# The first mixing tile's gate panel ahead of its spatial product, and the sample's normalised rows in four column parts

## The chip, the cores and the metric

The kernel runs on one core of one Trainium2 chip. The metric is the device time of one execution in microseconds (us). One execution was also profiled; its trace gives every instruction's start and length on each engine: TensorE (PE; PEld is its weight load), VectorE (DVE), ScalarE (ACT), GpSimd (POOL) and SyncE (SP), whose queue issues the DMAs.

## The reference, cut to what matters

A two-layer decoder step for 512 prompt tokens and 8 x 4 sample tokens, which share the weights. The change lies in layer 0, a gMLP mixer: three projections u, v and gate of the normalised input, a layer norm over v, a causal 128 x 128 product over positions within each of 8 groups, and the product of the three. The normalised v rows of the sample tokens are an output too.

```python
def layer_norm(x, g, b):
    x32 = x.astype(jnp.float32)
    mu = jnp.mean(x32, axis=-1, keepdims=True)
    xc = x32 - mu
    y = xc * lax.rsqrt(jnp.mean(xc * xc, axis=-1, keepdims=True) + EPS)
    return (y * g.astype(jnp.float32) + b.astype(jnp.float32)).astype(x.dtype)

def chunk_gmlp(xn, w_in, ln_g, ln_b, w_s, b_s, w_out):
    b_, t, _ = xn.shape
    u, v, gate = jnp.split(xn @ w_in, 3, axis=-1)
    v = layer_norm(v, ln_g, ln_b)
    c = min(CHUNK, t)
    causal = jnp.tril(jnp.ones((c, c), dtype=bool))
    ws = jnp.where(causal[None], w_s[:, :c, :c], 0.0)
    vc = v.reshape(b_, t // c, c, N_GROUPS_A, GROUP_A)
    s = jnp.einsum('gts,bnsgc->bntgc', ws, vc) + b_s[:, :c].T[None, None, :, :, None]
    s = s.reshape(b_, t, E_A)
    y = (u * s * jax.nn.silu(gate)) @ w_out
    return y, v
```

D_MODEL is 1024, E_A 2048, CHUNK 128, N_GROUPS_A 8.

## The kernel before, in words

All tokens, 512 + 32 = 544 columns, go through the layers together, with features on the partitions. A weight matrix is read in panels of 1024 x 128. One panel gives one tile of 128 features: `gemm` on TensorE makes 48 matmuls (8 slices of the depth, three products of high and low parts for full fp32 precision, two halves of 272 columns) into one of two accumulators `acc0` and `acc1`, taken in turn. The engines run queues of their own, written out by hand with semaphores and with hardware loops (`repeat`); the order in each engine's function is the order of execution.

A panel passes four steps: SyncE loads it into `raw` (four slots), ScalarE makes the high part `w_hi` (`split_next`, line 837), VectorE the low part `w_lo` (line 1589), TensorE multiplies. ScalarE and VectorE are AHEAD = 3 panels ahead of TensorE.

Layer 0 has first 16 value tiles (v), each transposed back to rows into `v_nat` with statistics taken by VectorE. When the last is in, VectorE closes the statistics (`normed`), ScalarE takes a root, VectorE finishes it (`normed` again). Then come 16 mixing tiles in two halves of eight. Each has an up product (u panel), a spatial product (lines 1271 and 1273: four matmuls for the prompt and one for the sample, in plain fp32) and a gate product (g panel), in this order on TensorE:

- ScalarE, `mix_tile`: two `split_next`, SiLU on the gate tile (line 931), `normalise` for the next tile (five activations into `vhat`, line 920), the copy of the finished tile to `act_hi` (line 935). `normalise(0, 0)` for the first tile stands ahead of the loop, and ahead of that one activation of 32 x 2048 into `v_out`, the sample's rows (line 911).
- VectorE, `mixed_tiles`: a `w_lo`, the up tile out of the accumulator into `u_r` (line 1781), `bs_ln` (line 1785), the spatial product out of `zb` and `ob` into `s_t` (lines 1790 and 1792), a `w_lo`, the gate tile out of the accumulator into `g_r` (line 1798), the low part `act_lo` (line 1615).
- GpSimd, `mix`: `u_r` times `s_t` (line 745), then times the gate (line 748). Ahead of its loop it multiplies `v_out` by the layer norm's gain (line 734) and adds its offset (line 736), 32 x 2048 each.

A spatial product waits for its `vhat` (`vh_made`), a product for its panel's `w_lo` (`lo_made`) and for the accumulator's last reader (`acc_read`). SyncE stores `v_out` behind the first half's output panels, after `vout_done`.

Of the kernel before, what the change touches and what calls it, by code (L numbers as in the profile page):

```python
# [21 lines left out]
F32 = mybir.dt.float32  # L22
# [3 lines left out]
ACT = mybir.ActivationFunctionType  # L26
ALU = mybir.AluOpType

P = 128
SLOTS = 4  # L30
# [41 lines left out]

def build(nc, x_prompt, x_sample, cache_k, cache_v, page_table, p_prompt, p_sample, g_norm, w_in_a, ln_v_g,
# [14 lines left out]
    QB = TP // P  # L88
# [39 lines left out]
    with ExitStack() as ctx:  # L128
# [6 lines left out]
        def size(shape):  # L135
            n = 4
            for s in shape[1:]:
                n *= s
            return n + (-n) % 32

        def place(name, shape, dt=F32, at=None):
            where = top[0] if at is None else at[0]
            t = nc.alloc_sbuf_tensor_at(name, shape, dt, offset=where)
            if at is None:
                top[0] += size(shape)
            else:
                at[0] += size(shape)
            return t
# [57 lines left out]

        at = [x1_base]
        vt = place("vt", [P, 2, T], F32, at)
        ws_nat = place("ws_nat", [P, NG, P], F32, at)
        params = place("params", [N_COL, P], F32, at)  # L210
        lng_bc = place("lng_bc", [NS, E_A], F32, at)
        lnb_bc = place("lnb_bc", [NS, E_A], F32, at)
        assert at[0] <= at_x1[0]

# [102 lines left out]
        def wait_apart(eng, semaphore, value):  # L317


            if isinstance(value, int):  # L320
                if value > 0:
                    eng.wait_ge(semaphore, value)
                return
            value = eng.to_reg(value)
            eng.wait_ge(const_set, N_CONST)
            eng.wait_ge(semaphore, value)
# [125 lines left out]
        def sl(n):  # L452
            return slice(n, n + 1) if isinstance(n, int) else bass.ds(n, 1)
# [16 lines left out]
        def _(sp):  # L470
# [46 lines left out]
            for hf in range(HALF):  # L517
                with repeat(sp, N_UG // SLOTS, (panel, SLOTS)) as i:
                    for k in range(SLOTS):
                        at0 = hf * D + (k // 2) * P + (k % 2) * 2 * E_A  # L520
                        load(w_in_a_v[:, :, bass.ds(i * (2 * P) + at0, P)])
                if hf == HALF - 1:
                    for n in range(KT):
                        if n == AHEAD:

                            sp.wait_ge(vh_made, N_AV)
                            embed_inputs(0)
                        load(w_out_a_v[hf][:, :, n * P:(n + 1) * P])
                    continue
                with repeat(sp, KT // SLOTS, (panel, SLOTS)) as i:  # L530
                    for k in range(SLOTS):
                        load(w_out_a_v[hf][:, :, bass.ds(i * (SLOTS * P) + k * P, P)])
                if hf == 0:

                    sp.wait_ge(vout_done, 1)
                    sp.dma_start(chunk_v_sample[0].rearrange("b q e -> (b q) e"), v_out[:, :]).then_inc(out_done, 16)

            def embed_panels(layer):
# [82 lines left out]
        def _(pool):  # L621
# [108 lines left out]
                .then_inc(bs_ready, 1)  # L730


            pool.wait_ge(vout_step, 1)
            pool.tensor_tensor(v_out[:, :], v_out[:, :], lng_bc[:, :], ALU.mult).then_inc(vout_step, 1)
            pool.wait_ge(vout_step, 2)
            pool.tensor_tensor(v_out[:, :], v_out[:, :], lnb_bc[:, :], ALU.add).then_inc(vout_done, 1)
            ytile = Count()

            def mix(hf):
                def turn():  # L740
                    for k in range(2):
                        ytile.step()

                        pool.wait_ge(s_ready, ytile.now())
                        pool.tensor_tensor(u_r[:, :], u_r[:, :], s_t[:, :], ALU.mult).then_inc(us_done, 1)  # L745
                        pool.wait_ge(us_done, ytile.now())
                        pool.wait_ge(silu_done, ytile.now())
                        pool.tensor_tensor(s_t[:, :], u_r[:, :], g_r[:, :], ALU.mult).then_inc(y_made, 1)

                with repeat(pool, N_UG // SLOTS, (ytile, 2)):  # L750
                    turn()

            mix(0)
# [70 lines left out]
        def _(act):  # L824
# [79 lines left out]
            with repeat(act, N_AV // SLOTS, (panel, SLOTS)):  # L904
                for k in range(SLOTS):
# [2 lines left out]
            act.wait_ge(normed, 1)  # L908
            nc.scalar.activation(ln_s[:, 1, :], ln_s[:, 0, :], ACT.Sqrt).then_inc(rooted, 1)
            act.wait_ge(normed, 2)  # L910
            nc.scalar.activation(v_out[:, :], v_nat[0:NS, QB, :], ACT.Identity, bias=ln_s[0:NS, 3, QB:QB + 1],
                                 scale=ln_s[0:NS, 2, QB:QB + 1]).then_inc(vout_step, 1)
            ytile = Count()

            def normalise(j, k):


                for t in range(TT):
                    n = P if t < QB else NS
                    ins = nc.scalar.activation(vhat[0:n, k, t, :], v_nat[0:n, t, bass.ds(j * P, P)], ACT.Identity,  # L920
                                               bias=ln_s[0:n, 3, t:t + 1], scale=ln_s[0:n, 2, t:t + 1])
                ins.then_inc(vh_made, 1)

            def mix_tile(j, jy, k, last=False):

                ytile.step()
                split_next()
                split_next()
                accs.step(2)
                act.wait_ge(acc_read, accs.now(2))  # L930
                nc.scalar.activation(g_r[:, :], g_r[:, :], ACT.Silu).then_inc(silu_done, 1)  # L931
                if not last:
                    normalise(j + 1, 1 - k)
                wait_apart(act, y_made, ytile.now())
                nc.scalar.activation(act_hi[1][:, bass.ds(jy, 1), :].rearrange("p a t -> p (a t)"), s_t[:, :],  # L935
                                     ACT.Copy).then_inc(x_hi, 1)

            accs.step(ACC_UG - 1 - TT)
            normalise(0, 0)
            for hf in range(HALF):  # L940
                turns = N_UG // SLOTS - (1 if hf == HALF - 1 else 0)
                with repeat(act, turns, (panel, SLOTS), (ytile, 2), (accs, 4)) as i:
                    for k in range(2):
                        mix_tile(i * 2 + (hf * KT + k), i * 2 + k, k)
                if hf == HALF - 1:
                    for k in range(2):
                        mix_tile(HALF * KT - 2 + k, KT - 2 + k, k, k == 1)
                    split_p(0)
                if hf == 0:
                    with repeat(act, KT // SLOTS, (panel, SLOTS), (accs, SLOTS)):  # L950
                        for k in range(SLOTS):
                            split_next()
                            accs.step()
                else:
                    with repeat(act, KT // SLOTS, (panel, SLOTS), (accs, SLOTS)) as i:
                        for k in range(SLOTS):
                            split_x(i * SLOTS + k, 0, g_ple_c[0])
                            split_next()
# [168 lines left out]
        def _(pe):  # L1127
# [137 lines left out]
            def spatial(k, g):  # L1265

                ytile.step()
                pe.wait_ge(vh_made, ytile.now())
                gs = bass.ds(g, 1)
                for c in range(QB):  # L1270
                    pe.matmul(zb[k][:, c * P:(c + 1) * P], vhat[:, k, c, :], ws_t[:, gs, :].rearrange("p a t -> p (a t)"),  # L1271
                              start=True, stop=True)
                pe.matmul(ob[k][:, 0:NS], vhat[0:NS, k, QB, :],
                          ws_ts[:, gs, :, :].rearrange("p a b q -> p (a b q)"), start=True, stop=True)\
                    .then_inc(mixed, 1)

            for hf in range(HALF):
                with repeat(pe, N_UG // SLOTS, (panel, SLOTS), (accs, 4), (ytile, 2)) as i:
                    for k in range(2):
                        gemm(0)  # L1280
                        spatial(k, i + hf * (NG // 2))
                        gemm(0)
                if hf == HALF - 1:
                    turn_p(0)
                with repeat(pe, KT // SLOTS, (panel, SLOTS), (accs, SLOTS)):
                    for k in range(SLOTS):
                        gemm(1, KT * (1 + hf) if k == 0 else None)
# [818 lines left out]
```

## Time and profile before

| | us |
|---|---|
| median of 3 runs | 1105.44 |
| lowest and highest of them | 1104.84 and 1111.07 |
| the profiled execution's own time | 1106.38 |
| its span, first to last instruction | 1104.7 |

The profile is of one execution. Its times count from the first instruction's start. An instruction's row gives its start and its length; a bracket behind it gives the engine's idle time ahead of it and what ended that. PEclk is the clock granted to TensorE as a share of full speed: 1.00 is 2.4 GHz, 0.50 is 1.2 GHz.

### The profile page before, as it was taken

Reading aid. Unit: us, or ns where it says so; the run is one execution under the profiler, and the core shown is the slowest. Engines: PE = TensorE matmul, PEld = TensorE weight load, DVE = VectorE, ACT = ScalarE, POOL = GpSimd, SP = SyncE. Lnnn points to the kernel's source line nnn. Section 1 sums busy time; section 2 is a strip of 40 time slices with the busy share of each in tenths; the row PEclk is TensorE's granted clock in tenths of the full one; section 3 lists DMA queues with packets and bytes.
Section 4 is the critical chain, followed back from the end, with each engine's and each line's share of the span. In section 5 each row is a group of like instructions: output and inputs, shape, how many; then the busy total and the mean of one; then the engine's idle time right before and its main releaser. Section 6 shows DMA issues by size and latency. Waiting matters only on the chain.

```text
span 1104.7 us, 20424 instructions
## 1 busy us (share of the span) xinstructions
PE 1053.6 (95%) x7928; PEld 962.0 (87%) x7928; DVE 587.8 (53%) x883; ACT 419.7 (38%) x686; POOL 228.3 (21%) x198
## 2 busy tenths in 40 slices
PE   6999989999999999999899999999987999899996
PEld 5889979999999999999888888888864766689996
DVE  6544454444244446665576786777566333246634
ACT  5111144442123333332355555555564222222421
POOL 2000042221022223424612212221001000013231
PEclk8999989999999999999999999999999899879998
DMA  9322212223322242322222122121243778703202
GB/s 250 100 77 77 76 39 76 76 76 106 95 77 76 76 127 65 95 78 65 70 77 78 58 64 85 54 83 57 57 164 115 298 289 306 212 20 94 61 1 82
DMA packets 148268, 111.29 MB, mean 101 GB/s; under 512 B 3970, under 2 KB 138258, under 8 KB 148114
## 3 DMA queue, kind: packets, MB, share of 16 engines
q1 hardware_dynamic: 148210, 110.49, 32.4%
q8 instruction: 39, 0.64, 0.2%
q14 instruction: 19, 0.16, 0.0%
HBM read 103.53 MB, written 6.95 MB: 100 GB/s over the span
## 4 chain that ended last, share of the span: by engine, by line
PE 90%; DVE 5%; ACT 3%; issue 1%; DMA 1%; SPq 0%; POOL 0%; DVEq 0%; ACTq 0%; POOLq 0%
PE acc L1146 64%; PE ob_pair L1302 2%; PE ob_pair L1380 2%; PE acc L1442 2%; PE zb L1500 2%; PE acc L1364 1%; PE zb L1271 1%; PE acc L1347 1%; PE acc L1367 1%; PE ob_pair L1456 1%; PE zb L1491 1%; PE ob_pair L1326 1%; PE zb L1347 1%; PE zb L1465 1%; DVE vt L1697 1%
## 5 line engine op out<-in xcount | busy, mean ns | idle before, releaser
L1146 PE MATMUL acc<-act_hi,w_hi 128*128 128x272 f32 x1904 | 402.5, 293 | 9.2 <-DVE act_lo L1618 4.9
L1146 PE MATMUL acc<-act_hi,w_lo 128*128 128x272 f32 x1904 | 395.0, 289 | 0.0
L1146 PE MATMUL acc<-act_lo,w_hi 128*128 128x272 f32 x1904 | 394.7, 289 | 0.0
L1146 PEld LDWEIGHTS acc<-act_hi,w_hi 128*128 128x128 f32 x1904 | 300.8, 189 | 14.2 <-issue 9.6
L1146 PEld LDWEIGHTS acc<-act_lo,w_hi 128*128 128x128 f32 x1904 | 301.1, 190 | 0.0
L1146 PEld LDWEIGHTS acc<-act_hi,w_lo 128*128 128x128 f32 x1904 | 299.2, 190 | 0.0
L837 ACT ACTIVATE w_hi<-raw 128x1024 fp32r<-128x1024 f32 x120 | 125.5, 1051 | 151.8 <-PE acc L1146 146.6
L1589 DVE TENSOR_TENSOR w_lo<-raw,w_hi 128x1024 fp32r<-128x1024 f32 x120 | 156.9, 1308 | 16.4 <-ACT w_hi L837 15.1
L683 POOL TENSOR_TENSOR raw<-raw,cols 128x1024 f32<-128x1024 f32 x32 | 65.5, 2052 | 172.0 <-DMA raw<-in_w_kv_dram 88.8
L745 POOL TENSOR_TENSOR u_r<-u_r,s_t 128x544 f32<-128x544 f32 x16 | 36.3, 2267 | 134.7 <-DVE s_t L1792 134.7
L931 ACT ACTIVATE g_r<-g_r 128x544 f32<-128x544 f32 x16 | 10.6, 660 | 109.6 <-DVE g_r L1798 109.6
L1867 DVE TENSOR_TENSOR soft_hi<-relz,absz 128x128 fp32r<-128x128 f32 (+3 forms) x64 | 42.5, 664 | 1.4 <-ACT absz L1006 1.4
L1798 DVE TENSOR_TENSOR g_r<-acc,rinv 128x544 f32<-128x544 f32 x16 | 11.6, 725 | 57.1 <-PE acc L1146 57.1
L1625 DVE TENSOR_TENSOR h<-acc,h 128x544 f32 x24 | 17.4, 725 | 44.5 <-PE acc L1146 41.6
L714 POOL TENSOR_TENSOR sq_a<-h 128x544 f32<-128x544 f32 x21 | 23.0, 1095 | 86.6 <-DVE h L1841 61.5
L1697 DVE TENSOR_TENSOR vt<-acc,rinv 128x544 f32<-128x544 f32 x16 | 11.6, 724 | 53.5 <-PE acc L1146 53.5
L1615 DVE TENSOR_TENSOR act_lo<-s_t,act_hi 128x544 f32 (+1 forms) x16 | 11.6, 726 | 51.0 <-ACT act_hi L935 51.0
L969 ACT ACTIVATE gate<-gate 128x544 f32<-128x544 f32 x16 | 10.6, 661 | 73.8 <-DVE gate L1832 73.8
L851 ACT ACTIVATE act_hi<-h,cols x16 | 12.0, 752 | 68.9 <-DVE h L1625 68.9
L1618 DVE SCALAR_TENSOR_TENSOR act_lo<-h,cols,act_hi (+1 forms) x24 | 27.8, 1178 | 19.4 <-ACT act_hi L851 19.4
L1442 PEld LDWEIGHTS acc<-ident,kpage 128*128 128x128 f32 x256 | 31.2, 153 | 7.7 <-issue 6.3
L1832 DVE TENSOR_TENSOR gate<-acc,rinv 128x544 f32<-128x544 f32 x16 | 11.6, 724 | 48.5 <-PE acc L1146 48.4
(260 smaller groups left out, 1359.4 us busy)
## 6 DMA issues: line engine op xcount, KB each, us to landing
raw<-in_w_in_a_dram SPq DMA_DIRECT2D x48, 512.0 KB, 3.9
kpage<-in_cache_k_dram SPq DMA_DIRECT2D x32, 512.0 KB, 5.9
vpage<-in_cache_v_dram SPq DMA_DIRECT2D x32, 512.0 KB, 5.3
raw<-in_w_out_a_dram SPq DMA_DIRECT2D x16, 512.0 KB, 3.8
raw<-in_w_ple_gate_dram SPq DMA_DIRECT2D x16, 512.0 KB, 3.7
raw<-in_w_kv_dram SPq DMA_DIRECT2D x16, 512.0 KB, 3.8
raw<-in_w_in_b_dram SPq DMA_DIRECT2D x16, 512.0 KB, 3.9
raw<-in_w_out_b_dram SPq DMA_DIRECT2D x8, 512.0 KB, 5.4
```

The lines of the kernel that those rows point to most:

```text
L683: pool.tensor_tensor(raw[:, s, :, :], raw[:, s, :, :], gain[:, :, None].to_broadcast([P, KT, P]), ALU.mult).then_inc(raw_scaled, 1)
L714: pool.tensor_tensor(sq_scratch[0][:, :], hn, hn, ALU.mult).then_inc(sq_step, 1)
L745: pool.tensor_tensor(u_r[:, :], u_r[:, :], s_t[:, :], ALU.mult).then_inc(us_done, 1)
L837: nc.scalar.activation(w_hi[:, s, :, :], raw[:, s, :, :], ACT.Copy).then_inc(hi_made, 1)
L1146: mm = pe.matmul(t[:, c, 0:TH], wt[:, s, kt, :], xt[:, kt, c * TH:(c + 1) * TH], start=start and kt == kts[0] and wt is w_hi and xt is xh, ...
L1302: mm = pe.matmul(t[:, c, 0:TH], wt[:, kt, cs], xt[:, kt, c * TH:(c + 1) * TH], start=kt == 0 and wt is wp_hi and xt is p_hi, stop=kt == PK ...
L1347: pe.matmul(z_ring[j % 2][e][:, 0:w], kt_t[r, par, kb * P:(kb + 1) * P], qt_t[r, par, kb * P:TP], start=True, stop=False, skip_group_check ...
L1442: mm = pe.transpose(t[:, m, g * P:(g + 1) * P], kpage[b % 2][:, g, (2 * two + m) * P:(2 * two + m + 1) * P], ident[:, :])
L1589: dve.tensor_tensor(w_lo[:, s, :, :], raw[:, s, :, :], w_hi[:, s, :, :].bitcast(F32), ALU.subtract)\
L1618: dve.scalar_tensor_tensor(one(act_lo[into]), one(h), gain[:, sl(n)], one(act_hi[into]).bitcast(F32), ALU.mult, ALU.subtract).then_inc(x_l ...
L1697: dve.tensor_tensor(halves(vt[:, k % 2, :]), both(t), halves(rinv[:, :]), ALU.mult)\
L1867: dve.tensor_tensor(soft_hi[:, e, a:a + w], r, z, ALU.add).then_inc(soft_done, 1)
```

## The change

TensorE's first two mixing tiles are written out ahead of the loop, and in the first of them the gate product stands ahead of the spatial product. ScalarE's first two tiles are written out too; the activation into `v_out` moves from ahead of the first `normalise` into tile 0, behind the `normalise` for tile 1. GpSimd's first four tiles are written out, and each is followed by one quarter (512 columns) of the sample rows' gain and offset. The two vectors for these, `lng_bc` and `lnb_bc`, move to the ends of the memory of `act_hi1` and `act_lo1`, tiles 4 to 7, which are written later. SyncE's store waits for four counts. VectorE's order is the same.

```diff
         at = [x1_base]
         vt = place("vt", [P, 2, T], F32, at)
+        at = [x1_base + size([P, KT, T]) - size([NS, E_A])]
+        lng_bc = place("lng_bc", [NS, E_A], F32, at)
         ws_nat = place("ws_nat", [P, NG, P], F32, at)
         params = place("params", [N_COL, P], F32, at)
-        lng_bc = place("lng_bc", [NS, E_A], F32, at)
+        at = [at_x1[0] - size([NS, E_A])]
         lnb_bc = place("lnb_bc", [NS, E_A], F32, at)
...
-                    sp.wait_ge(vout_done, 1)
+                    sp.wait_ge(vout_done, 4)
                     sp.dma_start(chunk_v_sample[0].rearrange("b q e -> (b q) e"), v_out[:, :]).then_inc(out_done, 16)
...
-            pool.wait_ge(vout_step, 1)
-            pool.tensor_tensor(v_out[:, :], v_out[:, :], lng_bc[:, :], ALU.mult).then_inc(vout_step, 1)
-            pool.wait_ge(vout_step, 2)
-            pool.tensor_tensor(v_out[:, :], v_out[:, :], lnb_bc[:, :], ALU.add).then_inc(vout_done, 1)
             ytile = Count()
 
+            def sample_row(c):
+
+                cs = slice(c * (E_A // 4), (c + 1) * (E_A // 4))
+                if c == 0:
+                    pool.wait_ge(vout_step, 1)
+                pool.tensor_tensor(v_out[:, cs], v_out[:, cs], lng_bc[:, cs], ALU.mult).then_inc(vout_step, 1)
+                pool.wait_ge(vout_step, c + 2)
+                pool.tensor_tensor(v_out[:, cs], v_out[:, cs], lnb_bc[:, cs], ALU.add).then_inc(vout_done, 1)
+
             def mix(hf):
-                def turn():
+                def turn(peeled=None):
                     for k in range(2):
                         ytile.step()
...
                         pool.tensor_tensor(s_t[:, :], u_r[:, :], g_r[:, :], ALU.mult).then_inc(y_made, 1)
-
-                with repeat(pool, N_UG // SLOTS, (ytile, 2)):
+                        if peeled is not None:
+                            sample_row(peeled * 2 + k)
+
+                if hf == 0:
+                    turn(0)
+                    turn(1)
+                with repeat(pool, N_UG // SLOTS - (2 if hf == 0 else 0), (ytile, 2)):
                     turn()
...
             act.wait_ge(normed, 2)
-            nc.scalar.activation(v_out[:, :], v_nat[0:NS, QB, :], ACT.Identity, bias=ln_s[0:NS, 3, QB:QB + 1],
-                                 scale=ln_s[0:NS, 2, QB:QB + 1]).then_inc(vout_step, 1)
...
                 if not last:
                     normalise(j + 1, 1 - k)
+                if first:
+                    nc.scalar.activation(v_out[:, :], v_nat[0:NS, QB, :], ACT.Identity, bias=ln_s[0:NS, 3, QB:QB + 1],
+                                         scale=ln_s[0:NS, 2, QB:QB + 1]).then_inc(vout_step, 1)
                 wait_apart(act, y_made, ytile.now())
...
             for hf in range(HALF):
-                turns = N_UG // SLOTS - (1 if hf == HALF - 1 else 0)
-                with repeat(act, turns, (panel, SLOTS), (ytile, 2), (accs, 4)) as i:
+                if hf == 0:
+                    mix_tile(0, 0, 0, False, True)
+                    mix_tile(1, 1, 1)
+                with repeat(act, N_UG // SLOTS - 1, (panel, SLOTS), (ytile, 2), (accs, 4)) as i:
...
             for hf in range(HALF):
-                with repeat(pe, N_UG // SLOTS, (panel, SLOTS), (accs, 4), (ytile, 2)) as i:
+                if hf == 0:
+                    gemm(0)
+                    gemm(0)
+                    spatial(0, 0)
+                    gemm(0)
+                    spatial(1, 0)
+                    gemm(0)
+                with repeat(pe, N_UG // SLOTS - (1 if hf == 0 else 0), (panel, SLOTS), (accs, 4), (ytile, 2)) as i:
                     for k in range(2):
                         gemm(0)
-                        spatial(k, i + hf * (NG // 2))
+                        spatial(k, i + (1 if hf == 0 else NG // 2))
                         gemm(0)
```

On TensorE, at the first mixing tile of the kernel before; `acc0` takes the up product, `zb0` and `ob_pair` the spatial product, `acc1` the gate product (the matmuls inside a product are left out):

```order
L1132 REGISTER_ALU [waits lo_made]
L1146 MATMUL acc0<-act_hi0_77,w_hi_75 128x272 [waits acc_read]
...
L1271 ISA [waits vh_made]
L1271 MATMUL zb0<-ws_t_88,vhat_87 128x128 x4
L1273 ISA
L1273 MATMUL ob_pair<-ws_ts_89,vhat_87 128x32
L1170 REGISTER_ALU
L1132 REGISTER_ALU [waits lo_made]
L1146 MATMUL acc1<-act_hi0_77,w_hi_75 128x272 [waits acc_read]
```

The same place in the changed kernel, up to the second tile's up product:

```order
L1165 MATMUL acc0<-act_hi0_77,w_hi_75 128x272 [waits acc_read,lo_made]
...
L1165 MATMUL acc1<-act_hi0_77,w_hi_75 128x272 [waits acc_read,lo_made]
...
L1290 MATMUL zb0<-ws_t_88,vhat_87 128x128 [waits vh_made]
L1290 MATMUL zb0<-ws_t_88,vhat_87 128x128 x3
L1292 MATMUL ob_pair<-ws_ts_89,vhat_87 128x32
L1165 MATMUL acc0<-act_hi0_77,w_hi_75 128x272 [waits acc_read,lo_made]
```

The wait for `vh_made` has moved behind the product into `acc1`.

On ScalarE, from the root to the first SiLU and the normalisation behind it, in the kernel before:

```order
L909 ACTIVATE ln_s<-ln_s 128x5
L911 ACTIVATE v_out<-v_nat,ln_s 32x2048
L920 ACTIVATE vhat<-v_nat,ln_s 128x128 x4
L920 ACTIVATE vhat<-v_nat,ln_s 32x128
...
L837 ACT_TABLE_LOAD
L837 ACTIVATE w_hi<-raw 128x1024
...
L837 ACTIVATE w_hi<-raw 128x1024
L930 REGISTER_ALU
L931 ACT_TABLE_LOAD
L931 ACTIVATE g_r<-g_r 128x544
```

And in the changed kernel, up to the copy of tile 0:

```order
L921 ACTIVATE ln_s<-ln_s 128x5
L931 ACTIVATE vhat<-v_nat,ln_s 128x128 x4
L931 ACTIVATE vhat<-v_nat,ln_s 32x128
L849 ACTIVATE w_hi<-raw 128x1024 x2
L942 ACT_TABLE_LOAD
L942 ACTIVATE g_r<-g_r 128x544
L931 ACTIVATE vhat<-v_nat,ln_s 128x128 x4
L931 ACTIVATE vhat<-v_nat,ln_s 32x128
L946 ACTIVATE v_out<-v_nat,ln_s 32x2048
L949 ACTIVATE act_hi_79<-s_t 128x544
```

`v_out` has moved from ahead of the first `vhat` to behind the second, and a table load ahead of `w_hi` is no longer there.

## Rows read from the trace of the kernel before

**Rows 1.** The page's part 4, the chain that ended last, by engine.
```profile
PE 90%; DVE 5%; ACT 3%; issue 1%; DMA 1%; SPq 0%; POOL 0%; DVEq 0%; ACTq 0%; POOLq 0%
```

**Rows 2.** The chain in order of time, 150 to 170: start, length, what.
```profile
150.74 2.07 PE zb L1271 x8
152.81 0.56 PE ob_pair L1273 x2
153.38 13.92 PE acc L1146 x96
167.30 0.89 PE zb L1271 x8
168.19 0.33 PE ob_pair L1273 x2
...
168.52 12.23 PE acc L1146 x96
```

**Rows 3.** TensorE's timeline about the first spatial product: start, length, what, idle before.
```profile
140.06 0.52 PE L1146 MATMUL acc<-act_hi,w_hi 128*128 128x272 f32 x2
...
145.92 0.41 PE L1146 MATMUL acc<-act_hi,w_lo 128*128 128x272 f32 x2
150.74 2.07 PE L1271 MATMUL zb<-ws_t,vhat 128*128 x8 [4.41 <-ACT vhat L920]
```

**Rows 4.** Windows: length; busy PE, PEld, DVE, ACT, POOL; PEclk, DMA share, GB/s.
```profile
150.70:157.00 6.30, 6.26 (x26) 5.98 (x27) 4.00 (x3) 4.48 (x4) 6.22 (x2) 0.50 0.20 59
482.00:519.00 37.00, 37.00 (x297) 37.00 (x296) 20.52 (x25) 10.79 (x15) 17.07 (x14) 1.00 0.25 72
960.00:980.00 20.00, 18.34 (x81) 14.19 (x81) 6.38 (x14) 4.51 (x6) 0.00 (x0) 0.51 0.27 71
```

**Rows 5.** ScalarE's timeline, 146 to 165.
```profile
146.58 2.09 ACT L911 ACTIVATE v_out<-v_nat,ln_s 32x2048 f32<-32x2048 f32 x1 [1.12 <-DVE ln_s L1750]
148.57 2.02 ACT L920 ACTIVATE vhat<-v_nat,ln_s 128x128 f32<-128x128 f32 x5
150.61 1.28 ACT L837 ACT_TABLE_LOAD   x1
151.91 2.00 ACT L837 ACTIVATE w_hi<-raw 128x1024 fp32r<-128x1024 f32 x2
...
162.08 0.66 ACT L931 ACTIVATE g_r<-g_r 128x544 f32<-128x544 f32 x1 [6.87 <-DVE g_r L1798]
162.65 2.02 ACT L920 ACTIVATE vhat<-v_nat,ln_s 128x128 f32 x5
164.57 0.64 ACT L935 ACTIVATE act_hi<-s_t 128x544 f32 x1
```

**Rows 6.** VectorE's timeline, 153 to 175.
```profile
153.00 1.35 DVE L1589 TENSOR_TENSOR w_lo<-raw,w_hi 128x1024 fp32r<-128x1024 f32 x1 [6.46 <-ACT w_hi L837]
...
154.90 4.05 DVE L1785 SCALAR_TENSOR_TENSOR bs_ln<-row_sum,cols,bs_bc 128x160 f32 x1
...
161.32 0.72 DVE L1798 TENSOR_TENSOR g_r<-acc,rinv 128x544 f32<-128x544 f32 x1
...
167.98 0.38 DVE L1785 SCALAR_TENSOR_TENSOR bs_ln<-row_sum,cols,bs_bc 128x160 f32 x1
168.68 0.25 DVE L1790 SCALAR_TENSOR_TENSOR s_t<-ob_pair,cols,bs_ln 128x32 f32<-128x32 f32 x1 [0.32 <-PE ob_pair L1273]
...
169.50 1.22 DVE L1589 TENSOR_TENSOR w_lo<-raw,w_hi 128x1024 fp32r<-128x1024 f32 x1
...
174.78 0.72 DVE L1798 TENSOR_TENSOR g_r<-acc,rinv 128x544 f32<-128x544 f32 x1 [4.06 <-PE acc L1146]
```

**Rows 7.** GpSimd's timeline, 148 to 165.
```profile
148.75 4.51 POOL L734 TENSOR_TENSOR v_out<-v_out,lng_bc 32x2048 f32<-32x2048 f32 x1 [94.64 <-ACT v_out L911]
153.34 5.42 POOL L736 TENSOR_TENSOR v_out<-v_out,lnb_bc 32x2048 f32<-32x2048 f32 x1
...
162.88 1.36 POOL L748 TENSOR_TENSOR s_t<-u_r,g_r 128x544 f32<-128x544 f32 x1 [0.41 <-ACT g_r L931]
```

More of the change, by code:

```diff
@@ L919, in normalise, with mix_tile @@
                     n = P if t < QB else NS
-                    ins = nc.scalar.activation(vhat[0:n, k, t, :], v_nat[0:n, t, bass.ds(j * P, P)], ACT.Identity,
+                    cs = slice(j * P, (j + 1) * P) if isinstance(j, int) else bass.ds(j * P, P)
+                    ins = nc.scalar.activation(vhat[0:n, k, t, :], v_nat[0:n, t, cs], ACT.Identity,
                                                bias=ln_s[0:n, 3, t:t + 1], scale=ln_s[0:n, 2, t:t + 1])
                 ins.then_inc(vh_made, 1)
-            def mix_tile(j, jy, k, last=False):
+            def mix_tile(j, jy, k, last=False, first=False):
                 ytile.step()
@@ L933, in mix_tile @@
                     normalise(j + 1, 1 - k)
+                if first:
+                    nc.scalar.activation(v_out[:, :], v_nat[0:NS, QB, :], ACT.Identity, bias=ln_s[0:NS, 3, QB:QB + 1],
+                                         scale=ln_s[0:NS, 2, QB:QB + 1]).then_inc(vout_step, 1)
                 wait_apart(act, y_made, ytile.now())
-                nc.scalar.activation(act_hi[1][:, bass.ds(jy, 1), :].rearrange("p a t -> p (a t)"), s_t[:, :],
+                nc.scalar.activation(act_hi[1][:, sl(jy), :].rearrange("p a t -> p (a t)"), s_t[:, :],
                                      ACT.Copy).then_inc(x_hi, 1)
@@ L940, in _ @@
             for hf in range(HALF):
-                turns = N_UG // SLOTS - (1 if hf == HALF - 1 else 0)
-                with repeat(act, turns, (panel, SLOTS), (ytile, 2), (accs, 4)) as i:
+                if hf == 0:
+                    mix_tile(0, 0, 0, False, True)
+                    mix_tile(1, 1, 1)
+                with repeat(act, N_UG // SLOTS - 1, (panel, SLOTS), (ytile, 2), (accs, 4)) as i:
                     for k in range(2):
-                        mix_tile(i * 2 + (hf * KT + k), i * 2 + k, k)
+                        if hf == 0:
+                            mix_tile(i * 2 + (2 + k), i * 2 + (2 + k), k)
+                        else:
+                            mix_tile(i * 2 + (hf * KT + k), i * 2 + k, k)
                 if hf == HALF - 1:
@@ L1268, in spatial @@
                 pe.wait_ge(vh_made, ytile.now())
-                gs = bass.ds(g, 1)
+                gs = sl(g)
                 for c in range(QB):
@@ L1277, in _ @@
             for hf in range(HALF):
-                with repeat(pe, N_UG // SLOTS, (panel, SLOTS), (accs, 4), (ytile, 2)) as i:
+                if hf == 0:
+                    gemm(0)
[5 more added lines that the diff above has]
+                with repeat(pe, N_UG // SLOTS - (1 if hf == 0 else 0), (panel, SLOTS), (accs, 4), (ytile, 2)) as i:
                     for k in range(2):
                         gemm(0)
-                        spatial(k, i + hf * (NG // 2))
+                        spatial(k, i + (1 if hf == 0 else NG // 2))
                         gemm(0)
```

## The prediction

> **What bounds the kernel now.** I read the page's chain of waits first, to see which engine sets the end: TensorE holds 90% of it [rows 1]. Time is therefore won only where TensorE waits or runs slowly. Then I read the chain in order of time around the edit. The reader is to see one hole: the chain enters the first spatial product (line 1271) at 150.74 us, behind ScalarE's normalisation, and from there it is TensorE without a break [rows 2]. TensorE's own rows give the size: the up product of mixing tile 0 (u0) begins at 140.06 and its last pair of matmuls ends at 145.92 + 0.41 = 146.33; the spatial product starts after 4.41 us of waiting for `vhat` [rows 3]. The same chain shows a second loss. The first spatial product takes 2.07 + 0.56 = 2.63 us, tile 1's takes 0.89 + 0.33 = 1.22; the 96 matmuls behind the first take 13.92 us, those behind the second 12.23 [rows 2]. The windows say why: behind the wait the granted clock is 0.50, the 1.2 GHz level, up to 157, where stretches without a wait have 1.00 [rows 4].
>
> Names: u, g and s stand for up product, gate product and spatial product, with the tile's number.
>
> **What the reordering removes.** TensorE's order u0, s0, g0, u1, s1 becomes u0, g0, s0, u1, s1.
>
> Terms: the wait 4.41; the slow spatial product 2.63 - 1.22 = 1.41; the slow matmuls 13.92 - 12.23 = 1.69. Sum 7.51 us. I check it from the other side. In before u1 ends at 167.30, where s1 begins. Without a wait u0 and g0 take 12.23 us plus a start-up of 0.15 (u0 took 146.33 - 140.06 = 6.27, half of 12.23 is 6.12) and end at 152.44; s0 ends at 153.66; u1, another 6.12, ends at 159.78. 167.30 - 159.78 = 7.52. This needs five things to be ready in time.
>
> 1. g0's weights. In before VectorE's first `w_lo` behind the wait runs from 153.00 to 154.35, while g0 begins at 153.38 and runs on into u1 [rows 2, 6]; so it is the split of a later panel, and those of u0, g0 and u1 (AHEAD = 3) were made before the wait. Nothing to pay.
> 2. g0's accumulator. `acc1` was last used by the value tiles' transpose, which VectorE reads ahead of the statistics in its own order, and on these `vhat` waits. Nothing to pay.
> 3. s0 needs `vhat` for tile 0. Normed figures are there at 146.58, when ScalarE begins the sample row `v_out`; `vhat` starts at 148.57 [rows 5]. `v_out` now stands behind the second normalisation, so `vhat` runs from 146.58 to 148.6. It is needed at 152.44: 3.8 us to spare. Were `v_out` left where it was it would still be in time, at 150.6; moving it buys nothing at this point.
> 4. u1 writes the accumulator that VectorE's `u_r` of tile 0 must have read. ScalarE goes on with the next `w_hi` at 148.6, half of 2.00 us each [rows 5]; VectorE's `w_lo` takes 1.22 and `u_r` as long as `g_r`, 0.72 [rows 6], so `u_r` ends at 149.6 + 1.2 + 0.7 = 151.6. A table load ahead of the copy, which before had (1.28 [rows 5]) and the new order does not show, would make it 152.9. u1 starts at 153.66: 0.8 to 2.1 us to spare.
> 5. s1 needs `vhat` of tile 1, and this is the tight one. From the end of s0: 0.16 to VectorE's `s_t` (168.52 to 168.68 [rows 2, 6]); 0.82 to its `w_lo` (168.68 to 169.50); 1.29 to `g_r` (1.22 and the step between); 0.76 to SiLU (`g_r` 161.32, SiLU 162.08); 0.57 to the normalisation; 2.02 for it; 0.15 to TensorE [rows 5, 6]. Sum 5.77 us against the 6.12 us of u1: 0.35 to spare. I take no wait; if one of the steps is late by x, x - 0.35 is lost, once.
>
> **What the sample row costs in its new place.** ScalarE's `v_out`, 2.09 us [rows 5], now stands between normalisation 1 and the `act_hi` copy of tile 0. Queued behind it are that copy, the next two `w_hi`, then SiLU 1; VectorE's `act_lo` waits for the copy, and behind it, in VectorE's order, `w_lo` and `u_r` of tile 1, for which u2 waits. Following it from s0's end at 153.66: normalisation 1 ends at 159.3, `v_out` at 161.3, the copy at 162.0, `w_hi` at 163.0, `w_lo` at 164.2, `u_r` at 165.0. u2 starts at 159.78 + 1.22 + 6.12 = 167.1. So 2.1 us remain.
>
> GpSimd's two passes of 4.51 and 5.42 us [rows 7] become eight of 512 columns. That operation is not in the trace: 4.51/4 = 1.13 is one bound, 1.36, the 544-column product `s_t` [rows 7], the other; I take 1.2, nearer to the quarter of the same instruction. They run behind each tile's second product, so nothing of the same tile waits for them, and the next tile's first product comes some five us later in before (164.24 to about 169.5, when VectorE has its `s_t` [rows 6, 7]). What they can hold up is VectorE: `bs_ln` of tile 0 took 4.05 us and ended with GpSimd's second pass (154.90 to 158.95 against 153.34 to 158.76), where the same instruction of tile 1 took 0.38 [rows 6, 7]. This delay of 3.67 us was hidden under the slow g0 in before and goes away, which counts for nothing. In the new order one chunk can stand ahead of `act_lo` and one ahead of `w_lo`: up to 2 x 1.2, but `act_lo` would start at 162.0, inside a chunk that began at 161.3, so it loses 0.5, and `w_lo` 1.2. `u_r` then ends at 166.7 instead of 165.0, still ahead of u2 at 167.1. In the tiles behind there is no `v_out` in ScalarE's queue, and VectorE idled 4.06 us ahead of `g_r` alone [rows 6]. I take 0, with 0 to 2 us as bounds for the four tiles.
>
> The Trainium skill speaks against this part. SBUF — State Buffer, section "Who interferes with whom", says that a VectorE instruction with two SBUF inputs and a GpSimd instruction that reads SBUF exclude each other, the first holding the port for its whole length. The two rows of `bs_ln` agree, 4.05 against 0.38; what the rule gives if every chunk falls badly is the third rival.
>
> **Costed at nothing, and why.** TensorE's first four products are now written out instead of looped: the gate products at 482 to 519 are written out too, and TensorE is busy in 37.00 of 37.00 us there [rows 4]. The SP queue's store of the rows waits for four counts instead of one; it stands behind the first half's output panels, which are loaded after the chunks of tiles 0 to 3 are long done, so the panel loads queued behind it do not wait for it. The new places of the two vectors touch no tile before the fifth, which is written behind the last chunk. ScalarE loses table loads in its loop, off the path.
>
> **A size that I cannot fix.** The clock falls in other places too: half speed at 960 to 980, although TensorE was busy for 18.34 of the 20.00 us [rows 4]. All of that now comes 7.5 us earlier, and a fall may come or go. The price of one is the one at 150.7: 1.41 + 1.69 = 3.1 us. I put it into the range, in both directions.
>
> **The sum.** The profiled execution has 1106.38 us, its span 1104.7; minus 7.5 is 1098.9 (span 1097.2). It lies 0.94 above the median of the runs, 1105.44, so on the median's footing the forecast is **1097.9 us**. Under 1% (11 us) a measurement of this kernel tells little from no change; 7.5 us is 0.7%.
>
> **The rivals.**
> - The clock falls all the same: only the 4.41 us come back, 1101.0. For it: the half speed at 960 to 980 lies over a busy engine. Against: this fall stands right behind 4.41 us without a matmul, and 37 us without a wait keep 1.00 [rows 3, 4]. 8%.
> - The wait moves instead of going: TensorE stands at u1 for `u_r` or at s1 for `vhat` for as long as it stood at s0. With 4.4 us given back and the clock falling again the time is 1105.4; with half of it 1101 to 1103. For it: 0.35 us to spare at s1. Against: 0.8 to 2.1 us at u1, and the steps have steady lengths. 7%. That the change does nothing at all is this case at its end.
> - Slower: each of the eight chunks holds VectorE for its whole length and no slack takes it. 8 x 1.36 = 10.9 us, less the 7.5 won: 1108.8. It decides from a stall of 1.9 us in each of four tiles. For it: `bs_ln` at 4.05. Against: the room of 0.4 us (after the delay of 1.7) at u2 and of 4.06 in a later tile. 3%.
>
> **How the numbers follow.** The forecast keeps 82%. The range goes from 1097.9 - 3.1 - 1.0 (a fall less, and the scatter of the medians; the two lower runs differ by 0.6) = 1093.8 to the second rival short of its end, 1103.5; outside remain the rest of that rival, the third, and a few per cent below. Faster by over 1% means below 1094.4: only with a fall fewer, 6%. Slower by over 1% means above 1116.5, which not even the third rival reaches alone: 2%. Within 1%: 92%.
>
> **What would show it.** Right: no TensorE idle time before the first spatial product; granted clock 1.00 from 140 on; both first spatial products at 1.2 us; s1 beginning near 159.8; `bs_ln` of tile 0 near 0.4 us; eight GpSimd chunks of 1.1 to 1.4 us, done by 210. Wrong: an idle row on TensorE ahead of s1 behind `vhat` or ahead of u1 or u2 behind `u_r`; a stretch at 0.50 near 150; or equal times up to 250 and a difference only later, from falls of the clock.

## The result, and the profile after

| | before | after |
|---|---|---|
| median of 8 runs, us | 1109.46 | 1098.38 |
| lowest and highest, us | 1104.84 and 1111.07 | 1096.72 and 1103.23 |
| the profiled execution's own time, us | 1106.38 | 1098.57 |
| its span, us | 1104.7 | 1096.8 |

The ratio is 0.9931, with a 95% interval of 0.9909 to 0.9953: faster by 0.7%, as forecast, and within 1%. (It is not the ratio of the two medians, which is 0.990; see the last part of why the prediction was right.) The two profiled executions differ by 7.8 us, against 7.51 forecast.

Both kernels' times scatter by some 6 us with the clock that TensorE was granted over the whole execution: before took 1104.8 to 1105.4 us in three of its eight runs and 1109.2 to 1111.1 in five. So the effect of each edit is also measured in the trace, from the first matmul of u0 to the start of a spatial product, where nothing else has changed.

First the chain in order of time after the change, the same stretch as [rows 2]: start, length, what.

```profile
139.22 12.27 PE acc L1165 x96
151.49 0.89 PE zb L1290 x8
152.38 0.33 PE ob_pair L1292 x2
152.71 6.22 PE acc L1165 x48
158.93 0.89 PE zb L1290 x8
159.82 0.33 PE ob_pair L1292 x2
160.16 12.23 PE acc L1165 x96
172.39 0.89 PE zb L1290 x8
```

u0 and g0 are one block of 96 matmuls, and s0 (0.89 + 0.33) follows with no idle time ahead of it. From u0's first matmul to s1 it is 158.93 - 139.22 = 19.71 us, where before took 167.30 - 140.06 = 27.24 [rows 2, 3]: 7.53 us less. To the start of s2 it is 33.17 against 40.70 (before's s2 begins at 180.76), again 7.53: nothing is given back in the next tile. The spans differ by 7.9: u0 began 0.84 earlier, ahead of the change (in the nine traces of this case it begins anywhere from 138.07 to 140.06, at 138.07 in a kernel with the old order), and 0.5 was lost behind s2.

The windows of after, columns as in [rows 4]: u0 and the start of g0, the rest of g0 with s0, u1 with s1, and the late stretch that was at half speed in before:

```profile
140.00:146.20 6.20, 6.20 (x52) 6.20 (x51) 4.99 (x18) 0.76 (x3) 0.00 (x0) 1.00 0.01 3
146.20:153.60 7.40, 7.40 (x60) 7.24 (x59) 2.87 (x5) 4.66 (x7) 0.00 (x0) 1.00 0.24 71
153.60:160.00 6.40, 6.40 (x53) 6.28 (x51) 1.96 (x3) 4.41 (x7) 3.62 (x2) 1.00 0.29 84
960.00:980.00 20.00, 18.37 (x121) 15.91 (x114) 9.78 (x15) 5.83 (x7) 1.09 (x1) 0.79 0.00 1
```

In the first three TensorE is busy throughout and the clock is 1.00 where [rows 4] had 0.50. The late fall of before is still there and comes earlier: the mean over 960 to 980 is 0.79, that over 950 to 960 is 0.57 (0.96 in before).

VectorE after the change: start, length, instruction, idle time ahead.

```profile
150.44 0.37 DVE L1811 SCALAR_TENSOR_TENSOR bs_ln<-row_sum,cols,bs_bc 128x160 f32 x1
152.88 0.25 DVE L1816 SCALAR_TENSOR_TENSOR s_t<-ob_pair,cols,bs_ln 128x32 f32<-128x32 f32 x1 [2.07 <-PE ob_pair L1292]
...
153.71 1.22 DVE L1615 TENSOR_TENSOR w_lo<-raw,w_hi 128x1024 fp32r<-128x1024 f32 x1
154.84 0.71 DVE L1824 TENSOR_TENSOR g_r<-acc,rinv 128x544 f32<-128x544 f32 x1
160.87 1.25 DVE L1641 TENSOR_TENSOR act_lo<-s_t,act_hi 128x544 f32 x1 [5.31 <-ACT act_hi L949]
162.04 2.30 DVE L1615 TENSOR_TENSOR w_lo<-raw,w_hi 128x1024 fp32r<-128x1024 f32 x1
164.27 0.71 DVE L1807 TENSOR_TENSOR u_r<-acc,rinv 128x544 f32<-128x544 f32 x1
```

ScalarE, which answers to [rows 5], and GpSimd with the first of the four column parts, which answers to [rows 7]:

```profile
145.64 2.03 ACT L931 ACTIVATE vhat<-v_nat,ln_s 128x128 f32<-128x128 f32 x5 [1.12 <-DVE ln_s L1776]
...
155.59 0.66 ACT L942 ACTIVATE g_r<-g_r 128x544 f32<-128x544 f32 x1 [4.71 <-DVE g_r L1824]
156.16 2.02 ACT L931 ACTIVATE vhat<-v_nat,ln_s 128x128 f32<-128x128 f32 x5
158.08 2.08 ACT L946 ACTIVATE v_out<-v_nat,ln_s 32x2048 f32<-32x2048 f32 x1
```

```profile
153.88 2.26 POOL L752 TENSOR_TENSOR u_r<-u_r,s_t 128x544 f32<-128x544 f32 x1 [100.69 <-DVE s_t L1818]
...
160.24 1.29 POOL L742 TENSOR_TENSOR v_out<-v_out,lng_bc 32x512 f32<-32x512 f32 x1 [2.50 <-ACT v_out L946]
161.61 1.65 POOL L744 TENSOR_TENSOR v_out<-v_out,lnb_bc 32x512 f32<-32x512 f32 x1
```

`vhat` for tile 1 ends at 156.16 + 2.02 = 158.18, and s1 begins at 158.93. `bs_ln` of tile 0 takes 0.37 us where [rows 6] has 4.05. The column parts do hold VectorE: `act_lo` takes 1.25 us beside them (0.72 in the next tile) and `w_lo` 2.30. Here it went by who started first: the `w_lo` at 153.71 starts ahead of GpSimd's product at 153.88 and takes 1.22, and there the product takes 2.26, where the like one of [rows 7] took 1.36. `u_r` of tile 1 ends at 164.98 all the same, ahead of u2, which begins half-way through the 96 matmuls, at 160.16 + 6.12 = 166.3.

### The profile page after: what moved, and what is told of

The parts are those of the page before. It is cut to its first block, busy times and chain, and to the rows that moved or that the text cites. A ratio compares the mean times of both kernels' runs of the same rounds, so it can differ in the third digit from the quotient of the medians.

```text
span 1096.8 us, 20385 instructions
## 1 busy us (share of the span) xinstructions
PE 1050.3 (96%) x7928; PEld 959.0 (87%) x7928; DVE 586.8 (53%) x883; ACT 410.5 (37%) x679; POOL 231.2 (21%) x204
## 4 chain that ended last, share of the span: by engine, by line
PE 91%; DVE 4%; ACT 2%; issue 1%; DMA 1%; SPq 0%; POOL 0%; DVEq 0%; ACTq 0%; POOLq 0%
PE acc L1165 65%; PE ob_pair L1328 2%; PE acc L1468 2%; PE ob_pair L1406 2%; PE zb L1526 2%; PE acc L1390 1%; PE zb L1290 1%; PE acc L1373 1%; PE acc L1393 1%; PE ob_pair L1482 1%; PE zb L1517 1%; PE ob_pair L1352 1%; PE zb L1373 1%; PE zb L1491 1%; PE zb L1502 1%
## 5 line engine op out<-in xcount | busy, mean ns | idle before, releaser
L1882 DVE TENSOR_SCALAR relz<-acc,bias 128x256 f32<-128x256 f32 (+1 forms) x32 | 18.2, 610 | 36.9 <-ACT absz L1016 36.9
L1894 DVE TENSOR_TENSOR relz<-relz,absz 128x128 f32<-128x128 f32 (+3 forms) x64 | 37.7, 589 | 0.0
```

The lines of the kernel that those rows point to most:

```text
L1894: dve.tensor_tensor(r, r, z, ALU.add).then_inc(soft_done, 1)
```

## The experiments

The theory: the wait ahead of s0 and the slow stretch behind it go because a product that needs no `vhat` stands there, and because the sample row's passes are off the next tiles' way. The rivals: the reordering alone does it; the sample row's move alone does it; the place of the activation matters; the slow stretch comes whatever TensorE waits for. No kernel leaves work out; two add matmuls whose results nothing reads. The trace of each (one execution per kernel), in us from u0's first matmul:

| kernel | to s1 | to s2 | TensorE's waits up to s2 |
|---|---|---|---|
| before | 27.24 | 40.70 | 4.41 at s0 |
| after | 19.71 | 33.17 | none |
| TensorE's order alone | 24.49 | 39.74 | 1.57 at u1, 1.64 at s1 |
| the sample row's move alone | 23.91 | 37.37 | 2.42 at s0 |
| after with whole passes | 19.72 | 40.30 | 5.2 at u2 |
| after, `v_out` ahead of normalisation 1 | 20.99 | 34.71 | 1.28 at s1 |
| after, `v_out` in its old place | 19.71 | 33.17 | none |
| before, the wait filled with matmuls | 24.45 | 38.18 | 0.22 at s0, 0.25 at s1 |

Starts are those of the chain. In the kernel with whole passes s1 is not on the chain; there its start in the timeline, 157.66, is taken 0.16 later, the step between the two views in after (158.77 and 158.93).

### TensorE's order alone

Before, with TensorE's part of the change and nothing of ScalarE's and GpSimd's.

```diff
             for hf in range(HALF):
+                if hf == 0:
+                    gemm(0)
+                    gemm(0)
+                    spatial(0, 0)
+                    gemm(0)
+                    spatial(1, 0)
+                    gemm(0)
...
```

> The kernel before with TensorE's new order alone: the gate product of tile 0 ahead of its spatial product; ScalarE's and GpSimd's order as in before, the sample rows whole and early. Theory (the order needs the sample rows out of the way): VectorE's bs_ln of tile 0 still stands about 4 us behind GpSimd's second pass, so the gate tile is read and the second vhat is made as late as in before. TensorE waits about 1.4 us ahead of the second up product and about 3.6 us ahead of the second spatial product, which begins 2.5 us earlier than in before, not 7.5; if the clock falls behind these waits the gain is 0 or less. Ratio to before 0.998 to 1.001. Rival (the order is the whole gain): no wait over 0.5 us, second spatial product 7.5 us earlier, ratio 0.993.

Measured: median of 10 runs 1103.5 us against 1108.9 (28 runs) for before, ratio 0.9967 (0.9941 to 0.9993). TensorE's rows in its timeline, GpSimd's second pass, VectorE's `bs_ln`, and two windows with the columns of [rows 4]:

```profile
153.41 0.49 PE L1146 MATMUL acc<-act_hi,w_hi 128*128 128x272 f32 x2 [1.57 <-DVE u_r L1788]
...
162.83 1.16 PE L1271 MATMUL zb<-ws_t,vhat 128*128 128x128 f32 x8 [1.64 <-ACT vhat L920]
...
153.18 4.05 DVE L1792 SCALAR_TENSOR_TENSOR bs_ln<-row_sum,cols,bs_bc 128x160 f32 x1
...
151.62 5.42 POOL L736 TENSOR_TENSOR v_out<-v_out,lnb_bc 32x2048 f32<-32x2048 f32 x1
...
152.00:157.00 5.00, 3.59 (x19) 3.62 (x20) 5.00 (x3) 1.40 (x2) 5.00 (x1) 0.74 0.37 108
162.00:167.00 5.00, 4.17 (x23) 4.01 (x24) 3.19 (x6) 3.22 (x6) 0.32 (x1) 0.77 0.17 50
```

The wait at s0 is gone and two others stand in its place: u1 waits for `u_r`, and s1 waits behind a `bs_ln` that ends when GpSimd's pass does. The Trainium skill, SBUF — State Buffer, section "Who interferes with whom", has a VectorE instruction with two SBUF inputs and a GpSimd instruction that reads SBUF shut each other out; the row, 4.05 us and ending 0.2 behind the pass, agrees. The clock falls behind each of the two waits. The wait at s1 is less than half of the 3.6 us expected, since u1 runs at the fallen clock and ends later itself (from 153.41 to 162.83 - 1.64 = 161.19, 7.78 us against 6.22 in after). The gain is 2.75 us up to s1 and 0.96 up to s2, where the whole change has 7.53: this is the forecast's second rival, the wait that moves, and it holds if the sample row stays where it was.

### The sample row's move alone

After, with TensorE's old order (u0, s0, g0).

```diff
             for hf in range(HALF):
-                if hf == 0:
-                    gemm(0)
-                    gemm(0)
-                    spatial(0, 0)
...
```

> The changed kernel with TensorE's old order: spatial product of tile 0 ahead of its gate product; the sample rows late and in parts as in the changed kernel. Theory: vhat is ready 2.0 us earlier, the wait ahead of the first spatial product shrinks from 4.4 to 2.4 us. If the clock still falls behind it, 2.0 us are won (ratio 0.998); if it does not, 5.1 us (2.0 and the 3.1 of the fall; ratio 0.995). Rival (the moved row is what counts, the order adds nothing): no wait, ratio 0.993.

Measured: 1102.59 us (10 runs), ratio 0.9962 (0.9939 to 0.9985). TensorE's first spatial product, the chain behind it, and the window about both:

```profile
147.80 1.15 PE L1290 MATMUL zb<-ws_t,vhat 128*128 x8 [2.42 <-ACT vhat L931]
...
149.34 13.68 PE acc L1165 x96
...
147.00:152.00 5.00, 4.20 (x22) 4.02 (x23) 3.11 (x6) 3.83 (x5) 0.00 (x0) 0.71 0.13 36
```

The activation ahead of the normalisation accounts for 4.41 - 2.42 = 1.99 us of the old wait, about its own length (2.09 [rows 5]). The remaining 2.42 are the statistics and the normalisation itself, which work moved ahead of s0 can cover. The clock falls here too, but later: s0 still takes 1.15 us, where before had 2.07, and the fall is in the 13.68 us behind it. So 3.3 us of the 7.53 are won, 1.3 more than expected for a fall. Each half alone leaves a wait and a fall; the halves won up to s2 sum to 0.96 + 3.33 = 4.3, less than the whole.

### Whole passes behind tile 0

After, with GpSimd's two passes over all 2048 columns behind tile 0 instead of four parts each behind tiles 0 to 3.

```diff
-                cs = slice(c * (E_A // 4), (c + 1) * (E_A // 4))
-                if c == 0:
-                    pool.wait_ge(vout_step, 1)
-                pool.tensor_tensor(v_out[:, cs], v_out[:, cs], lng_bc[:, cs], ALU.mult).then_inc(vout_step, 1)
-                pool.wait_ge(vout_step, c + 2)
-                pool.tensor_tensor(v_out[:, cs], v_out[:, cs], lnb_bc[:, cs], ALU.add).then_inc(vout_done, 1)
+                if c > 0:
+                    return
+                pool.wait_ge(vout_step, 1)
+                pool.tensor_tensor(v_out[:, :], v_out[:, :], lng_bc[:, :], ALU.mult).then_inc(vout_step, 1)
+                pool.wait_ge(vout_step, 2)
+                pool.tensor_tensor(v_out[:, :], v_out[:, :], lnb_bc[:, :], ALU.add).then_inc(vout_done, 4)
```

> The changed kernel with the sample rows in two whole passes of 2048 columns behind tile 0 instead of four parts behind tiles 0 to 3. Theory (the port is held for a pass's whole length): VectorE's act_lo of tile 0 waits behind the first pass (about 4 us) and the w_lo behind it for the second (about 4.5 us); the second up tile is read about 7.5 us later than in the changed kernel, and TensorE waits 5 to 6 us ahead of the third up product. Time 5 to 9 us above the changed kernel, ratio to before 0.998 to 1.001. Rival (splitting is not needed, the slack covers it): no wait on TensorE, ratio 0.993.

Measured: 1110.52 us (10 runs), ratio 1.001 (0.9984 to 1.0036): nothing is left of the gain. VectorE's and GpSimd's timelines, the chain at u2, and the window behind the wait:

```profile
159.75 4.56 DVE L1641 TENSOR_TENSOR act_lo<-s_t,act_hi 128x544 f32 x1 [5.31 <-ACT act_hi L949]
164.24 5.52 DVE L1615 TENSOR_TENSOR w_lo<-raw,w_hi 128x1024 fp32r<-128x1024 f32 x1
...
159.13 4.60 POOL L742 TENSOR_TENSOR v_out<-v_out,lng_bc 32x2048 f32<-32x2048 f32 x1 [2.49 <-ACT v_out L946]
163.87 4.80 POOL L744 TENSOR_TENSOR v_out<-v_out,lnb_bc 32x2048 f32<-32x2048 f32 x1
...
170.45 7.96 PE acc L1165 x48
...
167.00:172.00 5.00, 1.55 (x7) 1.55 (x8) 4.76 (x6) 0.00 (x0) 1.76 (x2) 0.54 0.15 44
```

s1 comes in time as in after. Then VectorE's `act_lo` and `w_lo` last as long as the passes beside them, `u_r` ends at 170.4, TensorE waits 5.2 us for it ahead of u2 and runs that product in 7.96 us instead of 6.12. By s2 7.1 us are lost against after. With the passes behind tile 0, the split into parts carries the whole gain; it is not a refinement. Whole passes at a later place, behind the first half's tiles say, were not run.

### `v_out` ahead of the second normalisation

After, with ScalarE's two steps exchanged in tile 0, which takes 2.08 us out of the room ahead of s1.

```diff
-                if not last:
-                    normalise(j + 1, 1 - k)
                 if first:
...
+                if not last:
+                    normalise(j + 1, 1 - k)
```

> The changed kernel with ScalarE's 2.08 us row activation ahead of the second normalisation instead of behind it. Theory (the room at the second spatial product is 0.35 to 0.6 us): TensorE waits 1.5 to 1.7 us ahead of it; with the clock at full speed the time is 1.5 us above the changed kernel, with a fall up to 4.6 us. Rival (there is more room than the steps show): no wait, same time as the changed kernel, 1098.4 us.

Measured: 1100.51 us (7 runs), ratio 0.9927 (0.9896 to 0.9958). By whole runs it can't be told from after; in the trace s1 waits and comes 1.28 us later than in after, s2 1.54, since a spatial product behind a gap takes 1.16 where after has 0.89. The wait is short of the 1.5 to 1.7 expected. TensorE's row and the window:

```profile
159.26 1.16 PE L1290 MATMUL zb<-ws_t,vhat 128*128 128x128 f32 x8 [1.28 <-ACT vhat L931]
...
157.00:162.00 5.00, 3.72 (x28) 3.34 (x28) 1.99 (x3) 4.65 (x9) 2.52 (x2) 1.00 0.04 13
```

The room ahead of s1 is thus 2.08 - 1.28 = 0.8 us. The clock stayed at 1.00 behind this wait, so no slow stretch was paid.

### `v_out` back ahead of the first normalisation

After, with the activation where before has it; one run.

```diff
             act.wait_ge(normed, 2)
+            nc.scalar.activation(v_out[:, :], v_nat[0:NS, QB, :], ACT.Identity, bias=ln_s[0:NS, 3, QB:QB + 1],
+                                 scale=ln_s[0:NS, 2, QB:QB + 1]).then_inc(vout_step, 1)
...
-                if first:
-                    nc.scalar.activation(v_out[:, :], v_nat[0:NS, QB, :], ACT.Identity, bias=ln_s[0:NS, 3, QB:QB + 1],
-                                         scale=ln_s[0:NS, 2, QB:QB + 1]).then_inc(vout_step, 1)
```

> The changed kernel with ScalarE's row activation back ahead of the first normalisation; TensorE's order and GpSimd's four parts as in the changed kernel. Theory (the activation's place costs TensorE nothing there): vhat of tile 0 is ready 2.1 us later but still before the gate product ends; the first up tile is read within 0.2 us of the second up product's start. TensorE waits at most 0.2 us; the second spatial product begins 19.7 to 19.9 us behind the first up product's start, as in the changed kernel (19.7). Rival (its place is part of the gain): a wait of 1 us or more ahead of the first spatial or the second up product.

Measured: 1097.32 us, where before had a median of 1105.17 (13 runs). The chain in order of time:

```profile
138.54 12.27 PE acc L1164 x96
150.81 0.89 PE zb L1289 x8
...
158.25 0.89 PE zb L1289 x8
```

19.71 us from u0 to s1, the same as in after. Once g0 stands ahead of s0, the place of the activation costs nothing; what matters is when GpSimd's passes run and how long each is.

### The wait filled with matmuls

Before, with 18 products of the identity with itself (4.18 us) between u0 and s0, into a bank that nothing reads until it is written again. TensorE is then busy through the wait, which stays as long as it was.

```diff
+                if hf == 0:
+                    gemm(0)
+                    for _ in range(18):
+                        pe.matmul(zb[1][:, 0:P], ident[:, :], ident[:, :], start=True, stop=True)
+                    spatial(0, 0)
+                    gemm(0)
...
```

> The kernel before with its order, and 18 matmuls of the identity with itself (about 4.0 us) on TensorE between the first up product and the first spatial product, into a bank that is overwritten later; they add work and change no result. Theory (the slow stretch comes from TensorE standing idle): the first spatial product begins when it did, near 10.7 us behind the up product's start, but the clock stays at 1.00: spatial product 1.2 us, the 96 matmuls behind it 12.2 us, the second spatial product 3.1 us earlier than in before. Ratio to before 0.997. Rival (the clock falls there whatever TensorE does, or the slow stretch is a cost of the loads and not of idling): 13.9 us again, ratio 1.000.

Measured: 1103.02 us (10 runs), ratio 0.9967 (0.9943 to 0.999). TensorE's timeline and the window over s0 and g0:

```profile
144.17 4.18 PE L1281 MATMUL zb<-ident 128*128 128x128 f32 x36
148.56 1.16 PE L1271 MATMUL zb<-ws_t,vhat 128*128 128x128 f32 x8 [0.22 <-ACT vhat L920]
...
162.52 1.16 PE L1271 MATMUL zb<-ws_t,vhat 128*128 128x128 f32 x8 [0.25 <-ACT vhat L920]
...
150.00:155.00 5.00, 5.00 (x41) 5.00 (x41) 4.08 (x3) 3.12 (x3) 4.92 (x2) 1.00 0.25 70
```

s0 begins 10.49 us behind u0's start (10.68 in before), so the product is nearly as late as ever, and yet s1 comes 2.8 us sooner, at a clock of 1.00. From s0 to s1 it is 162.52 - 148.56 = 13.96 us, where before has 16.56: with TensorE busy ahead of s0 the slow stretch is gone, and that alone is worth 2.6 us, with the small wait at s1 (0.25) already taken off. That wait appears because g0 is faster now and `bs_ln` still stands behind GpSimd's pass.

### The tail filled too

After, with 7, 2, 3 and 6 such products in four waits of the last sample step and behind it, where the clock fell in both kernels.

```diff
+            def fill(n, bank):
+                for _ in range(n):
+                    pe.matmul(bank[:, 0:P], ident[:, :], ident[:, :], start=True, stop=True)
...
+                if b == NB - 1:
+                    fill(7, acc[0][:, 0, :])
                 after_s(b)
...
+                if b == NB - 1:
+                    fill(2, acc[0][:, 0, :])
...
+            fill(3, zb[0])
             turn_outputs(NB - 1)
...
             turn_p(1)
+            fill(6, zb[0])
```

> The changed kernel with the same kind of added matmuls in the waits of the last sample step and behind it (7, 2, 3 and 6 of them, about 4 us in waits of 1.8, 0.5, 0.8 and 0.8 us or more); no result changes. In the changed kernel the clock is at 0.50 for most of 951 to 972. Theory (a short wait in thin work brings the fall): the clock stays at 1.00 through that stretch and 4 to 8 us come back, a time of 1090 to 1094 us, ratio to before 0.986 to 0.990. Rival (the thin matmuls there let the clock fall without any wait): clock 0.50 again, 1098 us or up to 2 us more.

Measured: median of 4 runs 1095.2 us (1089.92 to 1097.97), ratio to before 0.9873 (0.9829 to 0.9918): the lowest of all. Its interval overlaps that of after (0.9909 to 0.9953), so whole runs do not show that it beats after. The trace does. TensorE's last wait that both kernels have ahead of the first added matmul (at 953.93), in after and then in this kernel:

```profile
946.00 1.06 PE L1517 MATMUL zb<-vpage,ws_b 128*32 128x512 f32 x8 [0.48 <-DVE os_s L2022]
```

```profile
951.14 1.06 PE L1517 MATMUL zb<-vpage,ws_b 128*32 128x512 f32 x8 [0.48 <-DVE os_s L2032]
```

From there to the end of the span it is 1096.8 - 946.00 = 150.8 us in after and 1096.2 - 951.14 = 145.1 here. In the eight kernels without this filling it is 150.7 to 151.7. So 5.7 us came back, as the theory had it (4 to 8); the profiled execution is the slowest of the four, and had lost as much ahead of that point, where nothing was changed. The windows of this kernel, columns as in [rows 4]:

```profile
956.00:958.00 2.00, 2.00 (x15) 1.93 (x16) 0.00 (x0) 0.00 (x0) 0.00 (x0) 1.00 0.98 292
958.00:960.00 2.00, 2.00 (x19) 1.95 (x18) 0.00 (x0) 0.38 (x1) 0.00 (x0) 1.00 1.05 288
960.00:962.00 2.00, 2.00 (x13) 1.12 (x17) 0.38 (x2) 0.00 (x0) 0.00 (x0) 0.52 0.96 259
962.00:964.00 2.00, 2.00 (x16) 0.25 (x8) 0.00 (x0) 0.60 (x1) 0.00 (x0) 0.62 0.85 240
964.00:966.00 2.00, 2.00 (x20) 1.78 (x16) 0.69 (x1) 0.00 (x0) 0.00 (x0) 1.00 0.17 46
```

The clock holds up to 960, falls for some 3 us with TensorE busy for 2.00 of 2.00, and is back at 964. In after 950 to 960 has 0.57 and 960 to 980 has 0.79; here these are 1.00 and 0.91. So the waits account for a part of the fall only. What makes the remaining fall stays open.

## Why the prediction was right

**The sum.** 7.51 us were forecast at this place and 7.53 measured. The wait and the slow stretch are two things, as its terms have them: filling the wait gives back 2.6 us between s0 and s1 with the wait still there, where the terms 1.41 + 1.69 said 3.1. Of the missing 0.5, 0.25 is the small wait that then shows at s1, and 0.27 is in s0 itself: at a clock of 1.00 but behind a gap it takes 1.16 + 0.33 us and not 1.22. So that part of the term 1.41 is a cost of the gap and not of the clock; the sum is the same, since both go. That the 4.41 us of wait come back only together with the sample row's part was in the working (step 5 and `bs_ln`), and the first two experiments show it: either half leaves a wait, and a fall behind it.

**The steps of readiness.** g0's weights and accumulator were there (steps 1 and 2): no idle time in the chain up to s0. `vhat` of tile 0 was made between 145.64 and 147.67 and needed at 151.49 (step 3): 3.8 us to spare, as stated. `u_r` of tile 0 ended at 150.5, 2.2 us ahead of u1 at 152.71 (step 4), at the far end of the 0.8 to 2.1 stated, without a table load ahead of the copy. Step 5, the tight one, gave 0.35 us to spare; measured are 0.17 + 0.83 + 1.13 + 0.75 + 0.57 + 2.02 + 0.15 = 5.62 against a u1 of 6.22, 0.6 to spare, and 0.8 by the exchange of ScalarE's steps. The term that was off is "1.29 to `g_r`", which took 1.13; u1 took 0.1 more than its 6.12.

**Moving `v_out` buys nothing at this point** was borne out to the hundredth by its return to the old place: 19.71 us in both. Under TensorE's old order it does buy 2 us.

**The sample row's parts.** 1.2 us were taken for each, and 1.1 to 1.4 named as the sign of being right; the gain's parts took 1.29 but the offset's 1.65 to 1.68, outside it. Each of the offset's parts stood some 0.4 behind VectorE: in the kernel with `v_out` ahead of normalisation 1, where the first two met nothing, both took 1.26. The working let the parts hold VectorE and never the other way round, although [rows 7] had the second pass at 5.42 beside the first's 4.51, begun at 153.34 inside VectorE's `w_lo` of 153.00 to 154.35 [rows 6]. The delays at VectorE were as worked out, `act_lo` 0.5 and `w_lo` 1.1, against 0.5 and 1.2. u2 had 166.3 - 164.98 = 1.3 us left instead of 0.4: behind s0 the copy ended 0.3 sooner than worked out, and from there to `u_r` it took 0.4 less. The cost was 0 as taken. In the next three tiles `w_lo` still lost 0.9 each, and nobody waited. The third rival's mechanism is real: with whole passes the stall is 8 us in one tile, and the gain is gone. What kept it at nothing is that the delays of one tile together, 1.6 us, are less than the 2.9 us that u2 would have had to spare without them.

**The falls of the clock.** The forecast left 3.1 us in either direction for them. The eight runs of after span 1096.72 to 1103.23, all within the range, with the clock over the run at 0.976 in the fastest and 0.970 in the slowest. The 1097.9 was for the footing of the three runs of before then shown; five more raised before's median by 4 us, so the ratio of 0.9931 agrees with 7.5 us off 1105.44 (0.9932) although the medians now differ by 11. That after's median, 1098.38, lies 0.5 from the 1097.9 is in part luck: its single runs spread over 6.5 us, and the footing was three runs. What is shown is the 7.5 us at the place of the edit.

## What to carry to other kernels

A product that depends on a slow side computation goes behind one that doesn't; but follow each engine's queue from the new place on, since here the other half of the work, an elementwise pass on GpSimd beside VectorE, would have put the wait back one product later. An instruction that shuts another engine out should be cut until the delay that it causes is less than the slack of that engine's next deadline, and spread over as many tiles as that takes. A wait on TensorE is priced with the slow matmuls behind it (here 4.4 + 3.1), and whether these go with it is tested by filling the wait with idle products.

## What was not expected of the hardware

- Before's runs stood mostly in two groups, 1102 to 1105 us with a mean clock of 0.971 to 0.974 and 1109 to 1111 with 0.965 to 0.967. The traces show where such time goes: from s2 to the wait of 0.48 us at the product with `vpage` (952.98 in before, 946.00 in after), where the kernels differ only on ScalarE and GpSimd, off the path, it is 772.2 us in before and in the kernel with `v_out` in its old place, 773.6 in after and 779.3 in the kernel with the tail filled. Over 820 to 840 the clock was 0.87 in after and 0.67 in the last. A difference of half a per cent between two single runs says nothing here; the trace around the edit does.
- Behind waits of 1.57, 1.64, 2.42, 4.41 and 5.2 us the clock fell (0.50 to 0.77 in the windows about them), behind one of 1.28 us it did not. Nor is a wait needed for it: in the kernel with the tail filled, it fell at 960 with TensorE busy for all of 956 to 960.
- On 32 partitions the pass over 512 columns takes 1.26 us undisturbed, a little over a quarter of the 4.51 us of [rows 7].
